# Feed-forward steps in pairs on TensorE, the weight conversion behind VectorE's sums

### What is the reference?

```python
def swiglu(h, w_gate, w_up, w_down):                 # layers 0 and 1
    return (jax.nn.silu(h @ w_gate) * (h @ w_up)) @ w_down
...
def conv_ffn(x, g, w_up, dw_w, dw_b, w_down):        # layer 2
    h = causal_depthwise_conv(rms_norm_2(x, g) @ w_up, dw_w, dw_b)
    gate, up = h[..., :D_FF_2], h[..., D_FF_2:]
    return (jax.nn.silu(gate) * up) @ w_down
```

### Which lines change?

PE takes steps 1 to 20 in pairs: 32 wide products of both steps, then 32 narrow ones, then the 24 downs of the two steps before (12 behind the first pair). Step 21 stands alone as before. Each step's wide products now wait for `up_sum` of two steps earlier (the same banks, read out) where they waited for `prod_done`. On VectorE the conversion of the next low weights moves from between the two sums to behind them. ScalarE's and SyncE's programs are the same.

```diff
--- before.py
+++ after.py
@@ -1154,12 +1154,12 @@
                     dve.wait_ge(gate_done, m + 1)
                     dve.tensor_reduce(gs[:, :], gate[:, :].rearrange("p (a s) -> p s a", a=2), AX.X, ALU.add) \
                        .then_inc(gate_sum, 1)
-                    if 0 < jj < STEPS - 1:
-                        weights_before(j, i, jj)
                     dve.wait_ge(gate_sum, m + 1)
                     dve.wait_ge(block_used, n + 1)
                     dve.tensor_reduce(us[:, :], both[:, :].rearrange("p (a s) -> p s a", a=2), AX.X, ALU.add) \
                        .then_inc(up_sum, 1)
+                    if 0 < jj < STEPS - 1:
+                        weights_before(j, i, jj)
                     dve.wait_ge(up_sum, m + 1)
                     g, u = gs[:, :], us[:, :]
                     if layer == 2:
@@ -1948,26 +1948,38 @@
                         pe.wait_ge(t_lo, KD * e + k + 1)
                         first(k, xl, wh, 1, False)
 
-                def up(j, jj):
+                def up_wide(j, jj):
                     n, m = n0 + j, m0 + j
-                    ns, s = (n0 + jj) % 3, (m0 + jj) % 3
-
                     pe.wait_ge(hi_done, n + 1)
 
-                    pe.wait_ge(prod_done, m + 1)
-                    banks = [bank[4 + 2 * (jj % 2) + half] for half in range(2)]
+                    if isinstance(m, int):
+                        if m > 1:
+                            pe.wait_ge(up_sum, m - 1)
+                    else:
+                        pe.wait_ge(up_sum, m - 1)
                     for half in range(2):
+                        b = bank[4 + 2 * (jj % 2) + half]
                         for k in range(KD):
                             a = (2 * k + half) * P
-                            pe.matmul(banks[half][:, :].rearrange("p (a s) -> p a s", a=2), wh[ns][:, a:a + P],
+                            pe.matmul(b[:, :].rearrange("p (a s) -> p a s", a=2), wh[(n0 + jj) % 3][:, a:a + P],
                                       xhl[:, :, k, :], start=k == 0, stop=False, skip_group_check=True)
-                    pe.wait_ge(lo_done, n + 1)
+
+                def up_narrow(j, jj):
+                    pe.wait_ge(lo_done, n0 + j + 1)
                     for half in range(2):
+                        b = bank[4 + 2 * (jj % 2) + half]
                         for k in range(KD):
                             a = (2 * k + half) * P
-                            ins = pe.matmul(banks[half][:, 0:SEQ], wl[ns][:, a:a + P], xh[:, k, :], start=False,
+                            ins = pe.matmul(b[:, 0:SEQ], wl[(n0 + jj) % 3][:, a:a + P], xh[:, k, :], start=False,
                                             stop=k == KD - 1, skip_group_check=True)
                         ins.then_inc((gate_done, block_used)[half], 1)
+
+                def up_pair(j, jj):
+
+                    up_wide(j, jj)
+                    up_wide(j + 1, jj + 1)
+                    up_narrow(j, jj)
+                    up_narrow(j + 1, jj + 1)
 
                 def down_part(jj, t, c, first, last):
                     s = (m0 + jj) % 3
@@ -2018,19 +2030,24 @@
                 first_up()
 
 
-                up(1, 1)
-                for j in range(2, 7):
-                    up(j, j)
-                    down(j - 2, j - 2, j == 2)
+                up_pair(1, 1)
+                down(0, 0, True)
+                for j in (3, 5):
+                    up_pair(j, j)
+                    down(j - 2, j - 2)
+                    down(j - 1, j - 1)
                 with pe.Fori(1, LOOPED // 6) as i:
-                    for s in range(1, 7):
-                        up(6 * i + s, s)
+                    for s in (1, 3, 5):
+                        up_pair(6 * i + s, s)
                         down(6 * i + s - 2, s - 2)
-
-                for j in range(LOOPED + 1, STEPS - 1):
-                    up(j, j)
-                    down(j - 2, j - 2)
-                up(STEPS - 1, STEPS - 1)
+                        down(6 * i + s - 1, s - 1)
+
+                j = LOOPED + 1
+                up_pair(j, j)
+                down(j - 2, j - 2)
+                down(j - 1, j - 1)
+                up_wide(STEPS - 1, STEPS - 1)
+                up_narrow(STEPS - 1, STEPS - 1)
                 last_downs()
 
             pe.sem_inc(down_done, 3)
```

### What did one profiled run look like?

The page is one execution under the profiler, slowest core; times in us unless marked ns, Lnnn a source line. Parts: engine busy times, 40 slices in busy tenths (PEclk is TensorE's granted clock), DMA queues, the critical chain, the costliest instruction groups (busy, mean ns, idle before and its releaser), DMA issues.

```text
span 901.0 us, 14534 instructions
## 1 busy us (share of the span) xinstructions
PE 886.1 (98%) x5284; PEld 784.5 (87%) x5284; DVE 673.8 (75%) x1016; ACT 478.9 (53%) x748; POOL 51.4 (6%) x90
## 2 busy tenths in 40 slices
PE   9999999999999999999999999999999999999996
PEld 7888888889998888888888999998898788888885
DVE  5887766778646688677767787896654799999997
ACT  6654444456565664444434635555543665556554
POOL 3300000020000000000000500001100000000000
PEclk9999999999999999999999999999999999999999
DMA  8986766552532858667646775312544556676631
GB/s 251 303 238 202 208 177 177 161 175 85 167 135 95 227 174 242 180 182 210 185 128 199 186 201 178 110 48 71 170 171 128 164 179 186 197 209 185 175 107 48
DMA packets 186599, 153.49 MB, mean 170 GB/s; under 512 B 6113, under 2 KB 171617, under 8 KB 186546
## 3 DMA queue, kind: packets, MB, share of 16 engines
q1 hardware_dynamic: 185794, 150.36, 55.3%
q0 software_dynamic: 752, 2.39, 1.0%
HBM read 151.17 MB, written 1.05 MB: 169 GB/s over the span
## 4 chain that ended last, share of the span: by engine, by line
PE 85%; DVE 7%; ACT 5%; issue 2%; DMA 1%; SPq 0%; POOL 0%; POOLq 0%; ACTq 0%; DVEq 0%
PE bank L1962 26%; PE bank L1968 13%; PE bank L1812 12%; PE bank L1814 12%; PE bank L1813 12%; DVE wl L1067 2%; PE bank L1928 2%; ACT wh L576 2%; PE bank L1829 1%; PE bank L1917 1%; DVE yc L1434 1%; PE bank L2506 1%; PE bank L2040 1%; DMA x<-kvc 1%; PE bank L2485 1%
## 5 line engine op out<-in xcount | busy, mean ns | idle before, releaser
L1962 PE MATMUL bank<-xhl,wh 128*128 128x512 f32 x1008 | 240.2, 390 | 0.0
L1962 PEld LDWEIGHTS bank<-xhl,wh 128*128 128x128 f32 x1008 | 188.9, 188 | 40.8
L1968 PEld LDWEIGHTS bank<-xhl,wl 128*128 128x128 f32 x1008 | 129.3, 191 | 4.9
L1968 PE MATMUL bank<-xhl,wl 128*128 128x256 f32 x1008 | 130.6, 283 | 0.0
L1206 DVE TENSOR_TENSOR wl<-raw,wh 128x2048 fp32r<-128x2048 f32 x57 | 130.0, 2280 | 0.2 <-ACT wh L662 0.2
L1067 DVE TENSOR_TENSOR wl<-raw,wh 128x2048 fp32r<-128x2048 f32 (+3 forms) x51 | 104.6, 2062 | 29.2 <-ACT wh L576 29.0
L662 ACT ACTIVATE wh<-raw 128x2048 fp32r<-128x2048 f32 x57 | 108.7, 1907 | 1.4 <-DMA raw<-in_ffn_w_up 1.2
L1814 PE MATMUL bank<-dh,hl 128*128 128x512 f32 x264 | 103.4, 392 | 0.0
L1813 PE MATMUL bank<-dl,hh 128*128 128x512 f32 x264 | 103.1, 390 | 0.0
L1812 PE MATMUL bank<-dh,hh 128*128 128x512 f32 x264 | 102.9, 390 | 0.0
L576 ACT ACTIVATE wh<-raw 128x2048 fp32r<-128x2048 f32 (+3 forms) x52 | 89.9, 1742 | 18.5 <-DMA raw<-in_xattn_wq 4.9
(11 more groups left out here) (325 smaller groups left out, 1532.1 us busy)
## 6 DMA issues: line engine op xcount, KB each, us to landing
raw<-in_ffn_w_up SPq DMA_DIRECT2D x88, 512.0 KB, 5.9
draw<-in_ffn_w_down SPq DMA_DIRECT2D x66, 512.0 KB, 3.5
raw<-in_ffn_w_gate SPq DMA_DIRECT2D x44, 512.0 KB, 4.7
raw<-in_w_in SPq DMA_DIRECT2D x18, 512.0 KB, 5.4
raw<-in_mla_w_o SPq DMA_DIRECT2D x8, 512.0 KB, 3.7
raw<-in_xattn_wv SPq DMA_DIRECT2D x8, 512.0 KB, 4.7
raw<-in_w_out SPq DMA_DIRECT2D x8, 512.0 KB, 4.0
raw<-in_xattn_wq SPq DMA_DIRECT2D x8, 512.0 KB, 5.7
```

The source lines that it names most:

```text
L1962: pe.matmul(banks[half][:, :].rearrange("p (a s) -> p a s", a=2), wh[ns][:, a:a + P], xhl[:, :, k, :], start=k == 0, stop=False, skip_grou ...
L1968: ins = pe.matmul(banks[half][:, 0:SEQ], wl[ns][:, a:a + P], xh[:, k, :], start=False, stop=k == KD - 1, skip_group_check=True)
```

### How long did it take before?

| | us |
|---|---|
| median of 3 executions (901.71 to 903.88) | 903.49 |
| the profiled execution, its own time | 902.78 |
| its span from the first to the last instruction | 901.0 |
| PE busy | 886.1 (98%) |
| VectorE busy | 673.8 (75%) |
| ScalarE busy | 478.9 (53%) |
| wide products, line 1962, 1008 of them | 240.2 |
| narrow products, line 1968, 1008 of them | 130.6 |

### What happened to the run time?

Slower: a run takes 0.81% more time than it did.

| | us |
|---|---|
| the kernel before, median of 5 (901.4 to 903.88) | 902.1 |
| the change, median of 5 (908.09 to 912.4) | 909.19 |
| ratio, 95% interval | 1.0081 [1.0064, 1.0098] |
| the change timed again later, beside before there (902.61) | 908.14, 1.0052 [1.0038, 1.0066] |

The change is slower, by 5 to 7 us. The profiled execution of the changed kernel took 912.4 us, its span 910.5, where that of before had 901.0.

What follows compares the result with a forecast made beforehand. PE was taken as the bound, never held up in these layers. Terms 1.6 + 0.6 + 0.6 + 1.7 - 1.0 = +3.5 us gave 906.3 on the profiled execution, 907.0 as median; range 904.4 to 911.0 for this case, 902.6 to 910.5 overall.

Steps and rivals of the forecast that it cites:

- Joints: Fewer changes of product form on PE, 0.04 us saved for each of 30 pairs: -1.0 us, bounds -1.3 and 0.
- The middle of the layers: Inside the layers VectorE keeps up, 13.0 or 16.2 of a 16.60 us period, and the moved conversion costs nothing.
- Start of layer 2: Step 4's wide products wait for step 2's second sum on VectorE: +0.6 us, bounds 0 and 1.0.
- End of layer 0: Late block 22 load and late sums delay `normalise`, so PE waits at the transposes: +1.6 us.
- end of layer 1: Block 22's load and conversion come 1.97 us later, and PE waits for step 21's `hl`: +0.6 us.
- End of layer 2: VectorE alone delays step 21's `hl` beyond PE's 21 downs: +1.7 us, bounds 1.0 and 2.3.
- What follows each layer hangs on PE's end of it, so the delays pass on whole: After each layer, PE's end (98% busy over the span) sets what follows, so the summed +3.5 us reaches the total.
- The ends hide it: Rival: VectorE's last steps are done in time, only the joints count, 902.5 us; chance 0.14.
- VectorE becomes the bound of layer 2: Rival: VectorE's steps in layer 2 are 8.6 us long, nine pairs lose 0.6 each, 912 us; chance 0.06.
- All four banks stay full: Rival: each of 30 pairs waits 0.6 us as at step 4, 925 us; chance 0.03.
- Faster by more than the joints: Rival: gain beyond the joints, though no row shows more than 1.3 us to win; chance 0.05.

Runs made afterwards that it cites:

- the early load: The change with block 22's load issued ahead of the last load of down weights in layers 0 and 1: 906.33 us, 1.0045 of the kernel before.
- single last steps: The change with steps 19 and 20 taken singly, pairs up to step 18: 906.46 us, 1.0056 of the kernel before.
- two new profiles: The kernel before, unedited, profiled twice more: 903.36 and 901.64 us.
- the version with them and without delays: The change with pairs only for steps 1 to 18 of layers 0 and 1, layer 2 single, block 22's load ahead: 901.02 us, again 901.43.
- a start 2 us later: The kernel before with 25 idle products at the start of layer 1's feed-forward: 905.02 us, 1.0026 of the kernel before.

### Why was the prediction right, and what it left out?

**The forecast held: slower, with 909.19 and 908.14 inside the range** (inside both that it gives, 904.4 to 911.0 and 902.6 to 910.5), and each wait that it named stands in the trace at its place. The sum, though, was 3.5, and the feed-forward itself gave 4.9 and 4.5; the times lie 7.1 and 5.5 above before. The range was wide enough for a part that the prediction had put at nothing, TensorE's clock; that this part was no larger is luck.

- *Joints, -1.0.* A pair takes 16.567 us where two steps took 16.60 (162.95 is 0.32 less than 163.27): 30 joints give 1.0. The new joints, wide to wide and narrow to narrow, cost nothing that the trace shows.
- *The middle of the layers, nothing.* No wait in any pair but one. VectorE keeps up, and the conversion alone costs nothing (902.52); but behind the pairs it is not neutral: put back between the sums the feed-forward costs 5.0 us more, since its 2.2 us then keep the bank.
- *Start of layer 2, +0.6.* At the right step, for the right sum. It cost 0.93 (0.61 + 0.32): the shown wait is 0.64, and the shown idle time is again short of what is lost.
- *End of layer 0, +1.6; end of layer 1, +0.6.* 2.07 and 1.17 in the first trace, 1.91 and 0.88 in the second. The mis-sized step is the load of block 22: the prediction put the conversion behind it 1.97 us later; against the start of step 21's wide products it came 2.40 later (482.08 with 486.45 in layer 1, where it was 477.80 with 484.57). The load's issue was nearly as predicted, 2.06 later (475.35 with 486.45, before 471.41 with 484.57). The transfer took longer: in layer 1 the second half of the block landed 6.2 us after its issue, 5.9 in the trace of before and in the change's second trace, where the conversion came 2.09 later and the end was the shorter one. About 0.15 us of this end is left in both traces, and about 0.08 of it is the first product behind `hl`, whose follower starts 0.31 behind it. The prediction's own figures without that delay, 1.0 and 0.2 left, are what the early load left: 1.10 and 0.34. Early load and single last steps together bring both to 0.00, either alone does not. So these ends had two causes in a row, both of them named.
- *End of layer 2, +1.7.* 1.66, 1.69, and 1.68 with pairs there alone.
- *"What follows each layer hangs on PE's end of it, so the delays pass on whole."* This failed as far as it takes the rest of the program to last as long as before. Between layers 1 and 2 it lasted 4.17 us longer in the first trace and 0.78 in the second, by stretches at 1.2 GHz. (The first trace of before is itself 0.9 longer there than its last one, 218.39 with 217.51, with no such stretch; against 217.51 the second trace lost 1.66, about one stretch.) The kernel before has them too, in some executions: with a mean clock of 0.997 or less as their mark (0.996 with one, 0.998 without, in its two new profiles), they were in 22 of 58 timed runs of before, in 31 of 35 of the kernels that have pairs in layer 2, and in 15 of 52 of the other kernels. At about 1.8 us each the larger share accounts, by estimate, for about 1 us (0.5 x 1.8) between the 4.5 to 4.9 of the terms and the 5.5 to 7.1 measured, a second stretch in an execution for more. The mark is rough, since it counts every fall of the clock: with the conversion between the sums the profile has 0.997 by the fall at step 4 of layer 2 alone, and with pairs in layer 2 alone the fall at the run's end lasts 5.0 us inside the span, which would make 0.997 by itself. Without these two kernels 18 of 21 runs with pairs in layer 2 have it.

Why pairs in layer 2 go with more such runs stays open. In four of their six profiles it came near 600 us, ahead of layer 2, and in one of the eight profiles of the other kernels, which is too few to tell chance from cause; the pairs of layers 0 and 1 do not bring it by themselves (4 of 23 runs of the version with them and without delays), nor does a start 2 us later (3 of 12 runs). No run here shows a way in which layer 2 could act on an earlier section.

*The rivals.* "The ends hide it" fell with the first trace: all three ends are longer. "VectorE becomes the bound of layer 2" fell for the middle of the layer, but how little time VectorE has to spare shows at the end, where two single steps win back only 0.66 of 1.66. "All four banks stay full" fell: one wait, at step 4. "Faster by more than the joints" fell with the time.

### What carries over to other kernels?

Putting two steps side by side saves a change of form per pair, here 0.033 us, and moves every consumer of the first step back by almost half a step (3.65 of 8.30 us); in the middle of these loops spare time absorbed that, at their ends nothing did. Before pairing, look at what hangs on the last steps: the queue that loads the next stage's weights behind their buffers, and the last chain to the first product that needs it. Pair where the loop is long, leave its last steps single, and take the next stage's load out of the queue behind them: here that, with layer 2 left single altogether, turned 5 to 7 us of loss into 1.2 to 1.6 us of gain, 0.6 of it by the joints. Pairs in layer 2 with its last steps single still lost 1.0 us at that layer's end, so where the consumer has as little time to spare as VectorE there, do not pair.

### What was unexpected of the hardware?

TensorE's clock went to 1.2 GHz with PE shown busy (8.00 of 8.00 us up to 598, just ahead of the fall, and 3.20 of 3.20 us inside it), in a stretch of products of 30 to 256 columns, and in one execution of a program but not in the next, at 1.8 us of time. A difference of 2 us between single profiles of this kernel is therefore no evidence for an edit until the clock of the windows has been read.
